# Three projections of the own rows moved into the attention loop, half a projection per head

### What is the reference?

```python
def token_mix(x, w_in, b_in, ...):
    proj = x @ w_in + b_in
    qk_a, v_a, o_a, i_a, f_a, qkv_b, gates = jnp.split(proj, SPLIT_IDX, axis=-1)
    ...
    h_a = mlstm_chunkwise(q_a, k_a, v_a, i_a, log_f)
    y_a = head_norm(h_a, mh_norm_g) * jax.nn.sigmoid(o_a)
    y_b = stick_breaking_attention(q_b, k_b, v_b)           # 8 heads of 128
    g_a, g_b = jnp.split(gates, 2, axis=-1)
    merged = jax.nn.sigmoid(g_a) * (y_a @ w_branch_a) + jax.nn.sigmoid(g_b) * (y_b @ w_branch_b)
    return merged @ w_mix_out

def reference(...):
    x = layer_norm(ALPHA * x + 0.5 * swiglu(x, ffn 0))
    x = layer_norm(ALPHA * x + token_mix(x))
    x = layer_norm(ALPHA * x + 0.5 * swiglu(x, ffn 1))
    x = layer_norm(ALPHA * x + sigmoid(x @ w_ple_gate + b) * (p @ w_ple))
```

### Which lines change?

The projections o, g_a and g_b no longer run behind the loop. Each is cut in two halves of 512 columns, and heads 1 to 6 each take one half ("chunk"): 24 matmuls between the value product and the suffix sums. Their weights come as four more pieces per head through the loop's own split (ScalarE copy, GpSimd subtraction), over the same four segments, and now four raw buffers. The three sigmoids run at the end of head 6, Exp and Ln share one preloaded table set, and the first branch product and PLE are put ahead of the last head's suffix sums and value product. The GpSimd copy of the own rows of x falls away, and the ring of 1 MB slots gets one slot more.

```diff
-        raw = [RAW[:, 0:PC], RAW[:, PC:2 * PC]]
+        raw = [RAW[:, 0:PC], RAW[:, PC:2 * PC], EXTRA[:, 2 * PC:3 * PC], EXTRA[:, 3 * PC:4 * PC]]
...
+        def after_keys(h):
+            return [n for n in (B_K[h] + 4, B_Q[h] + 4) if n < N_SPLIT]
+
+        def after_chunk(h):
+            c = h - CHUNK_HEAD
+            return [n for n in range(B_CH[c] + 4, B_CH[c] + 8) if n < N_SPLIT] if 0 <= c < CHUNKS else []
...
+        def chunk_tensor(pe, c):
+            pe.wait_ge(sem("k_evac"), c + CHUNK_HEAD + 1)
+            for s in range(4):
+                pe.wait_ge(w_split, B_CH[c] + s + 1)
+                wh, wl = (w.rearrange("p (k n) -> p k n", k=2) for w in seg_of(B_CH[c] + s))
+                for k in range(2):
+                    last = three(PS[4], XH[:, 2 * s + k, OWN_T], XL[:, 2 * s + k, OWN_T], wh[:, k, :], wl[:, k, :],
+                                 s == 0 and k == 0, s == 3 and k == 1)
+                last.then_inc(sem("chunk_used"), 1)
+
+        def chunk_vector(dve, c):
+            t = GATES[c // 2][0][:, HALVES[c % 2]]
+            dve.wait_ge(sem("chunk_used"), 4 * c + 4)
+            dve.wait_ge(sem("b_own_in"), 48)
+            nc.vector.tensor_tensor(t, PS[4], t, ALU.add).then_inc(sem("chunk_evac"), 1)
...
+        def ya_turn_tensor(pe):
 
             pe.wait_ge(sem("ya"), H_A)
+            pe.wait_ge(sem("k_evac"), H_B)
             for j in range(2):
+                turn(HN, PS[4 + j], range(4 * j, 4 * j + 4)).then_inc(sem("ya_tr"), 1)
+
+        def branch_a_tensor(pe):
+
+            pe.wait_ge(sem("at_z"), H_B)
+            own_half(pe, O_BRA, L0, PS[2], "ya_lo", 1)
+            own_half(pe, O_BRA + 2, L0, PS[3])
...
 # GpSimd
             for h in range(H_B):
-                if h + 2 < H_B:
-                    lo_mix(pool, B_KQ + 2 * h + 4)
-                    lo_mix(pool, B_KQ + 2 * h + 5)
-                if h == H_B - 2:
-                    own_x_pool(pool)
-                if h == H_B - 1:
-                    own_lo_pool(pool, range(O_O, O_O + 4))
+                for n in after_keys(h) + after_chunk(h):
+                    lo_mix(pool, n)
                 suffix_pool(pool, h)
...
 # TensorE
                 if h >= 2:
                     av_tensor(pe, h - 2)
+                if h == H_B - 1:
+                    ya_turn_tensor(pe)
+                if CHUNK_HEAD <= h < CHUNK_HEAD + CHUNKS:
+                    chunk_tensor(pe, h - CHUNK_HEAD)
                 if h >= 1:
                     tri_tensor(pe, h - 1)
                 z_tensor(pe, h)
 
-            pe.wait_ge(sem("k_evac"), H_B)
-            own_rows(pe, O_O, L0, PS[4:6])
             av_tensor(pe, H_B - 2)
-            pe.wait_ge(sem("at_z"), H_B)
-            own_rows(pe, O_GA, L0, PS[2:4])
+            branch_a_tensor(pe)
             tri_tensor(pe, H_B - 1)
-            pe.wait_ge(sem("gate_evac"), 1)
-            own_rows(pe, O_GB, L0, PS[4:6])
+            ple_tensor(pe)
             av_tensor(pe, H_B - 1)
-            branches_tensor(pe)
+            branch_b_tensor(pe)
             ln1_rows_tensor(pe)
...
 # ScalarE
+            nc.scalar.preload_act_table_set("natural_log_exp_and_others")
             for h in range(H_B):
                 if h == 0:
                     head_scalar(act)
+                if h == H_B - 1:
+                    act.wait_ge(sem("p_in"), 16)
+                    nc.scalar.copy(PTH, PT).then_inc(sem("pt_hi"), 1)
+                    own_hi_to(act, O_BRA)
                 k_scalar(act, h)
                 qb_scalar(act, h)
...
+                for n in after_keys(h):
+                    hi_mix(act, n)
                 if h >= 2:
                     y_scalar(act, h - 2)
                 if h == H_B - 1:
+                    ya_hi(act, 0)
+                    ya_hi(act, 1)
+                    own_hi_to(act, O_BRA + 1)
+                for n in after_chunk(h):
+                    hi_mix(act, n)
+                if h >= 1:
+                    w_scalar(act, h - 1)
...
                 softplus_scalar(act, h)
...
                 sp_hi(act, h)
                 sf_hi(act, h)
+                if h == H_B - 2:
+                    for n in range(3):
+                        gate_scalar(act, n)
+                    nc.scalar.preload_act_table_set("natural_log_exp_and_others")
...
 # VectorE
             for h in range(H_B):
+                if h == H_B - 1:
+                    dve.wait_ge(sem("pt_hi"), 1)
+                    nc.vector.tensor_tensor(PTL, PT, PTH, ALU.subtract).then_inc(sem("pt_lo"), 1)
+                    own_lo_to(dve, O_BRA)
+                    branches_vector(dve)
                 qb_vector(dve, h)
                 if h == H_B - 1:
-                    own_lo_to(dve, O_O)
+                    ya_lo(dve, 0)
+                    ya_lo(dve, 1)
+                if CHUNK_HEAD <= h < CHUNK_HEAD + CHUNKS:
+                    chunk_vector(dve, h - CHUNK_HEAD)
```

More of the change, by code:

```diff
@@ L51 @@
 B_KQ = B_V[1] + 4
-N_SPLIT = B_KQ + 2 * H_B
-O_VA = 0
[L57 to L62, removed]
+CHUNKS = 6
+CHUNK_HEAD = 1
+B_K, B_Q, B_CH = [], [], []
+N_SPLIT = B_KQ
+for _h in range(H_B):
+    B_K.append(N_SPLIT)
+    B_Q.append(N_SPLIT + 1)
+    N_SPLIT += 2
+    if CHUNK_HEAD <= _h < CHUNK_HEAD + CHUNKS:
+        B_CH.append(N_SPLIT)
+        N_SPLIT += 4
+O_VA = 0
+O_BRA = O_VA + 4
+O_PLE = O_BRA + 4
+O_BRB = O_PLE + 1
+O_MIX = O_BRB + 4
 O_FFN2 = O_MIX + 4
@@ L87, in early @@
                 return t
-        MISC = buf("misc", 800)
+        MISC = buf("misc", 680)
         XB = buf("x_and_later", TT * D)
@@ L99, in build @@
             LNP = first.enter_context(nc.sbuf_tensor("ln_params", [P, 2048], F32))
-        G2R = early("mixer_parts", 17584, F32R)
+        G2R = early("mixer_parts", 17552, F32R)
         PTH, PTL = G2R[:, 11520:11776], G2R[:, 11264:11520]
-        G2 = buf("mixer", 17584)
+        G2 = buf("mixer", 17552)
+        EXTRA = buf("extra", 4096)
         PSP = [ctx.enter_context(nc.psum_tensor(f"banks{b}", [P, 2 * HALF], F32)) for b in range(4)]
@@ L190, in build @@
         L_P = (PTH, PTL)
-        raw_in = [sem("raw_in0"), sem("raw_in1")]
+        raw_in = [sem(f"raw_in{n}") for n in range(4)]
         w_hi = sem("w_hi")
@@ L199, in load @@
         def load(sp, n):
-            if n >= 2:
-                sp.wait_ge(w_split, n - 1)
-            sp.dma_start(raw[n % 2], w_split_in[n]).then_inc(raw_in[n % 2], 16)
+            if n >= 4:
+                sp.wait_ge(w_split, n - 3)
+            sp.dma_start(raw[n % 4], w_split_in[n]).then_inc(raw_in[n % 4], 16)
         def hi_piece(act, n, hi):
-            act.wait_ge(raw_in[n % 2], 16 * (n // 2) + 16)
-            nc.scalar.copy(hi, raw[n % 2]).then_inc(w_hi, 1)
+            act.wait_ge(raw_in[n % 4], 16 * (n // 4) + 16)
+            nc.scalar.copy(hi, raw[n % 4]).then_inc(w_hi, 1)
         def lo_piece(pool, n, hi, lo):
             pool.wait_ge(w_hi, n + 1)
-            nc.gpsimd.tensor_tensor(lo, raw[n % 2], hi, ALU.subtract).then_inc(w_split, 1)
+            nc.gpsimd.tensor_tensor(lo, raw[n % 4], hi, ALU.subtract).then_inc(w_split, 1)
         def seg_of(n):
             return fseg[(n - B_V0) % 4]
+        def after_keys(h):
[3 more added lines that the diff above has]
+            return [n for n in range(B_CH[c] + 4, B_CH[c] + 8) if n < N_SPLIT] if 0 <= c < CHUNKS else []
         def used(n):
+            if n in B_K:
+                return sem("k_done"), 2 * B_K.index(n) + 2
+            if n in B_Q:
+                return sem("qb_done"), B_Q.index(n) + 1
             if n >= B_KQ:
-                h, q = divmod(n - B_KQ, 2)
-                return (sem("qb_done"), h + 1) if q else (sem("k_done"), 2 * h + 2)
+                c = sum(n >= b for b in B_CH) - 1
+                return sem("chunk_used"), 4 * c + n - B_CH[c] + 1
             if n in B_KA:
@@ L247, in lo_mix @@
             pool.wait_ge(w_hi, n + 1)
-            w, h = (t.rearrange("p (k n) -> p k n", k=KC)[:, :, 2 * IF_STEP:] for t in (raw[n % 2], hi))
+            w, h = (t.rearrange("p (k n) -> p k n", k=KC)[:, :, 2 * IF_STEP:] for t in (raw[n % 4], hi))
             nc.gpsimd.tensor_tensor(h, w, h, ALU.subtract).then_inc(w_split, 1)
         OWN_SLOTS = [G2[:, 0:OPC], G2[:, OPC:2 * OPC], RAW[:, :], RING[:, 12288:12288 + OPC], RING[:, 14336:14336 + OPC],
[L254 to L260, removed]
+                     G2[:, 9216:9216 + OPC], G2[:, 6144:6144 + OPC], EXTRA[:, 2048:2048 + OPC]]
+        parts = [(SEG[:, OPC:2 * OPC], SEG[:, 2 * OPC:3 * OPC])]
+        parts += [(XR[:, 2 * OPC * i:2 * OPC * i + OPC], XR[:, 2 * OPC * i + OPC:2 * OPC * i + 2 * OPC]) for i in range(3)]
+        parts += [(SEG[:, 3 * OPC:4 * OPC], SEG[:, 0:OPC])]
+        POOL_ALONE = O_PG
+        SLOTS_FIRST = [0, 1, 6, 2, 7, 3, 4]
+        SLOTS_TURN = [0, 1, 7, 2, 3, 4, 5]
         def slot_of(n):
-            if n < O_O:
+            if n < O_BRA:
                 return (5, 0, 1, 5)[n]
[L267 to L271, removed]
+            m = n - O_BRA
```

(136 more changed lines are left out.)

103 lines of the change are left out of this document (38 added, 65 removed).

### What did one profiled run look like?

One profiled execution on the slowest core, in us unless ns is written; L12 is line 12 of the kernel. 1 busy time (PEld: TensorE's weight loads), 2 busy tenths in 40 slices (PEclk: granted clock), 3 DMA queues, 4 the chain that ended last, 5 costly groups with the idle time before them and its releaser, 6 DMA issues.

```text
span 1353.5 us, 14168 instructions; the slowest of 8 cores (1341.9 to 1353.5 us)
## 1 busy us (share of the span) xinstructions
PE 1293.2 (96%) x6045; PEld 1076.5 (80%) x6045; DVE 597.8 (44%) x664; ACT 451.3 (33%) x489; POOL 307.5 (23%) x193
## 2 busy tenths in 40 slices
PE   6999999999999999999998998989999998999985
PEld 5788888888888888888887887878888887767764
DVE  3222222223131314131328819971144347999877
ACT  4321111111111112121212333710046657857663
POOL 3131212222121212130403333311154433000001
PEclk9999999999999999999998999999999999999997
DMA  7520201111110101010201111004122227898993
GB/s 234 171 94 16 78 31 63 35 60 49 45 63 32 63 31 62 31 62 32 78 16 47 49 64 62 32 32 147 56 77 93 94 82 233 287 332 282 345 312 134
DMA packets 29763, 139.10 MB, mean 103 GB/s; under 512 B 3830, under 2 KB 4214, under 8 KB 21124
## 3 DMA queue, kind: packets, MB, share of 16 engines
q1 hardware_dynamic: 28372, 132.34, 29.2%
q10 hardware_dynamic: 1328, 5.85, 1.5%
HBM read 137.61 MB, written 0.52 MB: 102 GB/s over the span
## 4 chain that ended last, share of the span: by engine, by line
PE 75%; DVE 14%; DMA 6%; ACT 3%; issue 1%; POOL 1%; ACTq 0%; SPq 0%; DVEq 0%
PE banks L356 21%; PE banks L357 21%; PE banks L358 21%; DMA own_weights<-in_w_own 4%; DVE x_transposed L327 3%; PE banks L350 2%; PE banks L963 2%; DVE mixer L789 2%; DVE segments L327 2%; PE banks L1016 1%; PE banks L1159 1%; PE banks L971 1%; PE banks L352 1%; DMA raw<-in_w_split 1%; ACT x_transposed L320 1%
## 5 line engine op out<-in xcount | busy, mean ns | idle before, releaser
L356 PE MATMUL banks<-x_transposed,segments 128*128 128x512 f32 (+1 forms) x928 | 361.0, 389 | 16.3 <-DVE x_transposed L404 10.7
L358 PE MATMUL banks<-x_transposed,segments 128*128 128x512 f32 (+1 forms) x928 | 359.5, 387 | 0.0
L357 PE MATMUL banks<-x_transposed,segments 128*128 128x512 f32 (+1 forms) x928 | 359.4, 387 | 0.0
L213 POOL TENSOR_TENSOR segments<-raw,segments 128x1024 fp32r<-128x1024 f32 x76 | 186.2, 2462 | 602.7 <-ACT segments L208 602.5
L356 PEld LDWEIGHTS banks<-x_transposed,segments 128*128 128x128 f32 x928 | 175.7, 189 | 52.1 <-issue 13.9
L358 PEld LDWEIGHTS banks<-x_transposed,segments 128*128 128x128 f32 x928 | 175.6, 189 | 35.6
L357 PEld LDWEIGHTS banks<-x_transposed,segments 128*128 128x128 f32 x928 | 175.8, 189 | 35.1
L512 DVE TENSOR_TENSOR ffn_work<-ffn_work,banks 128x512 f32<-128x512 f32 x44 | 30.2, 687 | 389.2 <-ACT ffn_work L431 389.2
L524 DVE SCALAR_TENSOR_TENSOR x_and_later<-banks,x_and_later 128x512 f32<-128x512 f32 x176 | 120.3, 689 | 93.1 <-PE banks L358 91.9
L431 ACT ACTIVATE ffn_work<-banks 128x512 f32<-128x512 f32 x44 | 26.3, 599 | 368.0 <-PE banks L358 368.0
L356 PE MATMUL banks<-ffn_segments,ffn_hidden 128*128 128x512 f32 x352 | 137.8, 391 | 0.0
(11 more groups left out here) (232 smaller groups left out, 1609.2 us busy)
## 6 DMA issues: line engine op xcount, KB each, us to landing
raw<-in_w_split SPq DMA_DIRECT2D x99, 512.0 KB, 3.3
mixer<-in_w_own SPq DMA_DIRECT2D x34, 1024.0 KB, 12.5
own_weights<-in_w_own SPq DMA_DIRECT2D x21, 1024.0 KB, 12.1
raw<-in_w_own SPq DMA_DIRECT2D x11, 1024.0 KB, 10.5
x_and_later<-in_x_t SPq DMA_DIRECT2D x8, 512.0 KB, 8.6
x_and_later<-in_x_nat ACTq DMA_DIRECT2D x1, 4096.0 KB, 18.8
mixer<-in_b_vb SPq DMA_DIRECT2D x2, 512.0 KB, 4.3
x_and_later<-in_ln_g SPq DMA_DIRECT2D x2, 512.0 KB, 18.0
```

Source lines behind the costliest of these rows:

```text
L213: nc.gpsimd.tensor_tensor(lo, raw[n % 2], hi, ALU.subtract).then_inc(w_split, 1)
L356: nc.tensor.matmul(ps, lh, rh, start=start, stop=False)
L357: nc.tensor.matmul(ps, lh, rl, start=False, stop=False)
L358: return nc.tensor.matmul(ps, ll, rh, start=False, stop=stop)
```

### How long did it take before?

| what | value |
|---|---|
| median of 3 runs | 1370.42 us (1367.14 to 1515.22) |
| profiled execution: time / span | 1355.59 us / 1353.5 us |
| PE busy | 1293.2 us (96%) |
| VectorE, ScalarE, GpSimd busy | 597.8, 451.3, 307.5 us |
| HBM read | 137.61 MB |
| chain that ended last | PE 75%, DVE 14%, DMA 6%, ACT 3% |

### What happened to the run time?

The kernel now needs 0.96% more time.

The kernel after takes 1381.78 us (median) against 1368.94 us for the kernel before on the same chip: a ratio of 1.0096, 95% interval 1.0073 to 1.0119. It is slower by about 1%, well within 2%, but by more than the measurement is uncertain.

What follows compares the result with a forecast made beforehand. TensorE was taken as the limit, nearly full, with only idle time to win. About -11 us of idle time and +8 to 14 us of new waits meant no change that matters: 1371 us, range 1356 to 1387.

Steps and rivals of the forecast that it cites:

- balanced sum: Whole kernel: about -11 us of idle time gone against +8 to 14 us of new waits, no change that matters.
- TensorE is nearly full, and no matmul goes away: Loop and tail: TensorE is the limit; 144 matmuls, 33.7 us, move from tail to loop and none is removed.
- The price of the new waits: Loop and last head: stalls of 3 to 7 us and 5 to 7 us, +8 to 14 us in the sum.
- the ring: Loop heads: scores to suffix sums, chunk's last piece and two subtractions last about a head; 0.5 to 1.2 us stall each.
- the last head: Last head: sigmoids, two table loads and a copy precede ScalarE's keys, for which TensorE's transposes wait: 5 to 7 us.
- Idle time saved: Tail: most of TensorE's 9 us idle from 1100 us, and about 1.5 us at the first suffix sum, go.
- earlier loads for the second feed-forward block: Second FFN: its loads come earlier and may add a little, since its DMA share is 0.95; no size in us.
- The strongest counter-case: Loop: GpSimd and VectorE slow each other, ring some 29 us a head, adding 30 us: about 1402 us; chance of slower 0.08.
- 16.5 us from scores to suffix sums: Loop head: measured time from scores to suffix sums that the forecast took as part of the ring's length.

### Why was the prediction right in its class and range, and where the sum was off?

The forecast was 1371 us, 1356 to 1387, no change of over 2%; the measured 1381.78 us against 1368.94 us (ratio 1.0096) lies in the range, and the change is under 2%, but it is a real loss of about 1%, which the forecast's balanced sum did not have.

**The main cause.** Moving the three projections into the loop made two new waits, worth 13.8 us together on the slowest cores at an equal clock of 0.98. In the loop, a ring of work (scores, softplus, suffix sums, ScalarE's copies, two subtractions of GpSimd, the chunk's last piece) set the pace at up to 25.1 us a head. With ScalarE's copy of the chunk's third piece moved ahead of the copy of the suffix sums and the copy of the keys, the head took 23.56 us, all of it TensorE's work, and the loop lost 6.8 us of its time. In the last head TensorE waited 7.2 us for rows that stood behind three sigmoids and two table loads of ScalarE. With that copy moved, and the last head's work on ScalarE, VectorE and TensorE put in another order as well, the stretch from the scores of head 6 to the end of the mix took 72.4 us instead of 79.5, and the whole stage from head 0 to the end of the mix 213.7 us instead of 227.4; the kernel before has 214.3. By the medians of the eight cores these are 213.6, 228.9 and 214.2 us. The ratio to the kernel before fell from 1.0079 (1.0036 to 1.0121) to 0.9976 (0.9929 to 1.0024).

**TensorE is nearly full, and no matmul goes away: right.** The moved work, about 34 us, left the tail and came back in the loop. A gain could come from idle time alone.

**The price of the new waits, 8 to 14 us: right in the sum, in part for another reason.** For the ring 3 to 7 us were forecast, and 6.8 measured (6.9 to 8.7 over all eight cores); for the last head 5 to 7 us, and 7.0 measured. But the forecast had TensorE's transposes wait for the keys. The copy of the keys ended at 1168.8 us, and the transposes started at 1171.8, when VectorE had multiplied the rows by the sigmoid: an estimated 3 us of the 7.2 come from a step that the forecast did not name.

**Idle time saved, about 11 us: this is the step that failed.** With both waits removed the stage is only 0.6 us shorter than before, and the kernel, in executions with a granted clock of 0.98 on all eight cores, some 6 us faster (1348.06 to 1351.68 us against 1354.59 to 1359.09). TensorE still waits 6.5 us in the tail for VectorE's splits of the branch and mix pieces, against 5.9 us before. A likely reason, which no run took apart, is that with the projections go the matmuls that hid a part of these splits, and the branch and mix products come up against the same splits sooner. The gain that there is lies behind the mix: 135.0 us in the kernel after and 136.5 with both waits removed, against 140.2 us (medians of the cores 134.7, 135.0 and 138.5). There the chain of waits goes through four loads in a row in the kernel before, 56.7 us, and through two with both waits removed, 35.0 us. So the traces point to earlier loads for the second feed-forward block, which the forecast had add "a little", for most of what was won. The bytes moved agree: 272 GB/s over 140.23 us are 38.1 MB, 273 over 136.47 us are 37.3; the 0.9 MB less are an estimated 2.6 us at the 340 GB/s of that stretch. Whether this is the added slot of 1 MB or slots that come free sooner, no run shows. For the kernel after, the sum is 13.8 us of waits, less 0.6 and 5.2: 8.0 us, and the two spans differ by 8.1 us (1362.7 and 1354.6).

**The strongest counter-case: the right mechanism, a smaller size.** It had GpSimd and VectorE slow each other until the ring took 29 us a head. VectorE's clamp of the scores takes 0.69 us in heads 2 to 7 of the kernel before and 3.49 us in the ring's slow heads: in one it starts at 1051.91 us, while GpSimd's subtractions run without a gap, and ends 0.57 us after the last of them, which runs from 1052.43 to 1054.83 us. That is 2.8 us of the 25.07. An estimate from these rows, 22.3 us, puts the ring without it below the 23.56 us that TensorE needs for a head. So the forecast's size for the ring came out partly by luck: its 16.5 us from scores to suffix sums were those of head 0, where the clamp already took 2.55 us. No run removed the slowing alone. The Trainium skill, SBUF — State Buffer, section "SBUF: two separate sides", has VectorE and GpSimd share a pair of ports that whoever starts first holds for its whole instruction, while the other is blocked; the 3.49 us agree.

**The clock.** Two traces of different occasions suggested a loss of 26 us, with 0.80 against 0.96 in a stretch ahead of the moved code. With the clock equal in both kernels (0.98) the loss was 8 us. The slow stretches do not come with the change: they were absent when the same kernel ran again on another occasion, at 1365.45 us. In the first comparison the kernel before, too, took 1367.14 us at best, some 10 us more than the 1357.70 and 1356.96 us of the later ones; its clock there is not on record.

### What carries over to other kernels?

Work that moves into a loop where the main engine is full can at best save the idle time at the place that it leaves, so ask first what that idle time waits for; here it was the splits, and they stayed, and the little that was won came from loads that were done sooner. Then follow the loop's side work round once, through every engine in program order, and compare the ring with the main engine's work per turn: one copy placed ahead of two others was worth 6.8 us here, and a change of order in the last head 7.0 us. Before two traces are compared, compare their granted clocks over stretches that the change does not touch.

### What did the runs show of the hardware?

With the same program, all eight cores showed a granted clock of 0.80 to 0.82 from 720 to 905 us on one occasion, and 0.94 to 0.96 on another; both came out of a wait of 4.2 us there, after 220 us at 1.00. 0.81 lies between the clock's two levels of 1.2 and 2.4 GHz. The Trainium skill, TensorE: Matmul & The Clock Gate, Part 1 ("Seeing it yourself"), tells of a peak-current limit that takes a die to 13/16 (81.2%) when three or more of its cores run dense matmuls. The level agrees; the condition does not fit by itself, since all eight cores ran dense at 1.00 from 500 to 720 us on both occasions. What sets it off here stays open.

VectorE and GpSimd slowed each other in both directions: a clamp of 0.69 us took 3.49 us beside GpSimd's subtractions of 1024 columns (2.40 us each), and one GpSimd addition of 0.47 us took 2.40 us while VectorE subtracted a piece of 2048 columns.
